# Second block's mixing in another order, and key scores directly behind their query

**Profiler page.** How to read it: one execution, slowest core, us unless ns; L and a number is a source line. 1 busy time by engine, 2 the same in 40 slices (tenths; PEclk the granted TensorE clock), 3 DMA queues, 4 the chain that set the end, 5 groups by cost and what they waited for, 6 DMA issues and landing times.

```text
span 2378.4 us, 25810 instructions
## 1 busy us (share of the span) xinstructions
PE 1973.8 (83%) x8464; PEld 1295.8 (54%) x8464; DVE 1527.1 (64%) x3656; ACT 671.6 (28%) x1245; POOL 1234.6 (52%) x828
## 2 busy tenths in 40 slices
PE   7999999999998669887777777796598887777776
PEld 6889988789987554443323333485554433233232
DVE  6442126421136669887888776567598887888776
ACT  6644446544446222111011100254212110110100
POOL 6758868578861336555444444121455554444441
PEclk9999999999999779999999999897799999999999
DMA  5435544345562269999999999641599999999996
GB/s 175 158 116 197 184 145 168 124 159 185 185 220 89 89 253 405 421 420 421 421 421 421 421 420 422 264 148 68 195 398 421 420 421 421 421 421 421 421 421 276
DMA packets 118012, 700.21 MB, mean 294 GB/s; under 512 B 13968, under 2 KB 13968, under 8 KB 51856
## 3 DMA queue, kind: packets, MB, share of 16 engines
q0 software_dynamic: 73728, 536.90, 54.6%
q1 hardware_dynamic: 44176, 161.96, 19.7%
HBM read 697.76 MB, written 1.05 MB: 294 GB/s over the span
## 4 chain that ended last, share of the span: by engine, by line
PE 39%; DMA 38%; DVE 15%; issue 3%; ACT 3%; POOL 2%; DVEq 0%; SPq 0%; POOLq 0%; ACTq 0%
PE ps L635 38%; DMA late_row<-in_table,arena 21%; DMA arena<-in_table,arena 15%; DVE arena L2242 2%; DMA row_sb<-in_table,arena 2%; DVE late_row L2242 2%; DVE diag L2252 1%; POOL w_split L1159 1%; DVE arena L1964 1%; ACT arena L1485 1%; ACT w_split L1285 1%; DVE row_sb L2242 0%; PE ps L667 0%; DVE arena L2208 0%; POOL arena L1245 0%
## 5 line engine op out<-in xcount | busy, mean ns | idle before, releaser
L1159 POOL TENSOR_TENSOR w_split<-raw,w_split 128x1024 fp32r<-128x1024 f32 x260 | 630.3, 2447 | 377.1 <-ACT w_split L1285 375.7
L635 PE MATMUL ps<-late_row,diag 128*128 128x512 f32 x1000 | 471.8, 615 | 127.0 <-DVE diag L2252 127.0
L635 PE MATMUL ps<-arena,diag 128*128 128x512 f32 x888 | 437.4, 637 | 123.3 <-DVE diag L2252 123.2
L635 PE MATMUL ps<-hT_hi,w_split 128*128 128x256 f32 x2624 | 508.2, 291 | 28.7 <-POOL w_split L1159 23.9
L635 PEld LDWEIGHTS ps<-hT_hi,w_split 128*128 128x128 f32 x2624 | 423.5, 195 | 38.9 <-issue 27.7
L1245 POOL DMA_INDIRECT late_row<-in_table,arena x250 | 286.3, 1145 | 304.0 <-PE ps L635 285.6
L1245 POOL DMA_INDIRECT arena<-in_table,arena x222 | 249.6, 1124 | 326.5 <-PE ps L635 272.2
L635 PEld LDWEIGHTS ps<-late_row,diag 128*128 128x128 f32 x1000 | 185.3, 194 | 403.7 <-DVE diag L2252 214.4
L635 PE MATMUL ps<-hT_lo,w_split 128*128 128x256 f32 x1312 | 376.5, 287 | 0.0
L635 PEld LDWEIGHTS ps<-arena,diag 128*128 128x128 f32 x888 | 169.9, 200 | 373.1 <-DVE diag L2252 198.4
L2242 DVE CUSTOM_DVE_ANT_0 late_row<-late_row,x_res 128x1024 f32<-128x1024 f32 x250 | 308.6, 1240 | 100.2 <-DMA late_row<-in_table,arena 100.1
(11 more groups left out here) (253 smaller groups left out, 1840.5 us busy)
## 6 DMA issues: line engine op xcount, KB each, us to landing
raw<-in_stream SPq DMA_DIRECT2D x288, 512.0 KB
row_sb<-in_row SPq DMA_DIRECT2D x2, 2306.5 KB, 11.0
late_row<-in_table,arena POOLq DMA_INDIRECT x250, 30.5
arena<-in_table,arena POOLq DMA_INDIRECT x222, 30.5
arena<-in_sub SPq DMA_DIRECT2D x2, 1024.0 KB, 10.6
arena<-in_small SPq DMA_DIRECT2D x2, 640.0 KB, 8.6
x_res<-in_x SPq DMA_DIRECT2D x1, 1024.0 KB, 5.7
out_x<-x_res SPq DMA_DIRECT2D x2, 512.0 KB
```

Source lines behind the costliest of these rows:

```text
L635: ins = nc.tensor.matmul(o, lhsT, rhs, start=start, stop=stop)
L1159: pool.tensor_tensor(w_lo[pair], raw[:, at % raws, :], w_hi[pair].bitcast(F32), ALU.subtract).then_inc(lo_ready, 1)
```

**Old kernel.**

| | before |
|---|---|
| three runs | 2378.75, 2380.55, 2380.61 us (median 2380.55) |
| the profiled execution | 2380.22 us, of it span 2378.4 us |
| busy share of the span | TensorE 83%, VectorE 64%, GpSimd 52%, ScalarE 28% |
| mean granted TensorE clock | 0.946 |
| mean rate of DMA | 294 GB/s |
| chain that ended last | TensorE 39%, DMA 38%, VectorE 15% |

**Reference program.**

```python
proj = x @ w_in[l]
(sc_b, sc_c, sc_h, m_cq, m_ckv, m_kr, cf_a, cf_g, sw_q, sw_k, sw_v) = jnp.split(proj, pts, axis=-1)
y_sc = short_conv_mixer(sc_b, sc_c, sc_h, ...)    # gb * conv3(gc * h)
y_mla = mla_attention(m_cq, m_ckv, m_kr, ...)     # 4 causal heads with rope
y_cf = conformer_conv(cf_a, cf_g, ...)            # silu(layer_norm(conv31(a * sigmoid(gate)) + b))
y_sw = swa_sink_attention(sw_q, sw_k, sw_v, ...)  # 4 heads, window 128, sinks
mix = jnp.concatenate([y_sc, y_mla, y_cf, y_sw], axis=-1)
mix = rms_norm_2(...)                             # over each of 16 groups of 64
h = layer_norm(ALPHA * x + mix @ w_out[l], ln1_g[l], ln1_b[l])
x = layer_norm(ALPHA * h + peer_ffn(h, ...), ln2_g[l], ln2_b[l])
```

**Change tried.**

- In TensorE's list the third part of the short convolution (`scb`) is projected ahead of the window attention, the group means of the short convolution come inside it, and the long convolution's transposes and the first output product come ahead of MLA's attention. The output products run in the order SC, SW, CF, MLA (CF was last); w_out's chunks are packed in that order.
- In VectorE's list all 31 taps of the long convolution are done by the time the short convolution is done; they ended behind MLA's output before. VectorE also splits chunks 22 and 23, which GpSimd split.
- ScalarE's list follows, with three activations on one column (`tried`) ahead of functions that need another table.
- `layer_norm` gives way to `norm_by_tile`: the first half's sums and statistics are taken for both tiles, then each tile's second half, and each tile gets its own root.
- The second head's key scores come directly behind its query; before, they stood behind the first half of the third query. ScalarE empties them before it splits the next chunk.
- At the layer's end, the subtraction of the mean comes ahead of the wait for the root.

The diff, cut to its core:

```diff
-DVE_LOW = range(8, 22)
+DVE_LOW = range(8, 24)
...
-    p += [(n, "act", 0) for n in ("uq0", "uq1", "kv0", "kv1")] + [("sch", "dve", 2)]
-    p += [(f"wT{h}", "act", 0) for h in range(AH)]
+    p += [(n, "act", 0) for n in ("uq0", "uq1", "kv0", "kv1")] + [("sch", "dve", 2), ("scb", "act", 2)]
+    p += [(n, "act", 0) for n in ("wT0", "wT1", "wT2", "scn", "wT3")]
     p += [(f"kT{h}", "act", 0) for h in range(AH)]
-    p += [("scb", "act", 2)] + [(f"ms{h}", "dve", 0) for h in range(AH)]
-    p += [("scn", "act", 0), ("mTw", "dve", 0)]
-    p += [(f"pT{h}", "act", 0) for h in range(AH)]
-    p += [("cvT", "act", 0), ("mTm", "dve", 0), ("mTc", "dve", 0)]
+    p += [(f"ms{h}", "dve", 0) for h in range(AH)]
+    p += [(n, "act", 0) for n in ("cvT", "pT0", "pT1", "pT2")] + [("mTw", "dve", 0), ("pT3", "act", 0)]
+    p += [("mTc", "dve", 0), ("mTm", "dve", 0)]
...
-                def attend(k0, name, values, sums):
+                def attend(k0, name, values, sums, between):
...
+                        if h in between:
+                            between[h]()
...
+                def group_means():
+                    b = open_bank(pe, B, "scn")
+                    pe.wait_ge(sc_squared, 1)
+                    for k in range(2):
+                        w.mm(b[:, k * SEQ:(k + 1) * SEQ], group_mean, sc_sq[:, k, :], True, True, bank_full if k else None)
+
...
+                project("scb")
+                attend(0, "wT", lambda s, h: mtok[:, s, 384 + 64 * (h // 2):448 + 64 * (h // 2)], acc[1], {2: group_means})
...
-                project("scb")
...
-                mix_transposes("mTw", SW, 1)
-                attend(AH, "pT", lambda s, h: vtok[:, s, h, :], acc[3])
-                pe.wait_ge(sc_ready, 1)
-                mix_out(0, SC)
...
+                pe.wait_ge(sc_ready, 1)
+                mix_out(0, SC)
+                attend(AH, "pT", lambda s, h: vtok[:, s, h, :], acc[3], {2: lambda: mix_transposes("mTw", SW, 1)})
+                after_emptied(pe, B, "mTw")
+                mix_out(0, SW)
                 pe.wait_ge(outs_read, 2)
                 mix_out(1, SC)
-                after_emptied(pe, B, "mTw")
-                mix_out(0, SW)
-                mix_transposes("mTm", MLA, 2)
+                mix_transposes("mTc", CF, 2)
                 mix_out(1, SW)
+                mix_transposes("mTm", MLA, 3)
+                after_emptied(pe, B, "mTc")
+                mix_out(0, CF)
                 after_emptied(pe, B, "mTm")
                 mix_out(0, MLA)
-                mix_transposes("mTc", CF, 3)
+                mix_out(1, CF)
                 mix_out(1, MLA)
-                after_emptied(pe, B, "mTc")
-                mix_out(0, CF)
-                mix_out(1, CF)
...
-                query(1, 0)
-                query(1, 1)
-                for h in range(2, HEADS_FIRST):
+                for h in range(1, HEADS_FIRST):
                     query(h, 0)
-                    key_scores(h - 1)
                     query(h, 1)
-                key_scores(HEADS_FIRST - 1)
+                    key_scores(h)
...
+                A(tried[1], eps2[:, 0:1], ACT.Silu)
                 act.wait_ge(cfg_ready, 1)
                 A(mix2[:, :, 512:768], cvt, ACT.Silu).then_inc(cfmix_ready, 1)
-                root(4, std_x2[:, :, 8:12], ss_x2[:, :, 8:12], 1.0 / 64, eps2)
...
+                A(tried[2], eps2[:, 0:1], ACT.Sqrt)
+                root(3, std_x2[:, :, 8:12], ss_x2[:, :, 8:12], 1.0 / 64, eps2)
+                w.one(N2_MIX + 5)
+                root(4, std_x2[:, :, 4:8], ss_x2[:, :, 4:8], 1.0 / 64, eps2)
+                mix_high("mTc", CF)
...
                 empty_query(1)
+                empty_scores(1)
                 query_high_part(2, 1)
                 gate_exp(0)
-                empty_scores(1)
...
+                def norm_by_tile(step):
+
+                    half = [slice(c * 512, (c + 1) * 512) for c in range(2)]
+                    for t in range(TT):
+                        dve.wait_ge(out_full, 3 + t)
+                        step(V.scalar_tensor_tensor(out=hpre[:, t, half[0]], in0=x_res[:, t, half[0]], scalar=ALPHA,
+                                                    in1=acc[2 * t], op0=ALU.mult, op1=ALU.add))
+                    step.settle()
+                    for t in range(TT):
+                        step(V.bn_stats(bn[:, t, 0, :], hpre[:, t, half[0]]))
+                    for t in range(TT):
+                        dve.wait_ge(out_full, 5 + t)
+                        step(V.scalar_tensor_tensor(out=hpre[:, t, half[1]], in0=x_res[:, t, half[1]], scalar=ALPHA,
+                                                    in1=acc[2 * t + 1], op0=ALU.mult, op1=ALU.add))
+                        step.settle()
+                        step(V.bn_stats(bn[:, t, 1, :], hpre[:, t, half[1]]))
+                        step.settle()
+                        step(V.bn_aggr(mv[:, t, :], bn[:, t].rearrange("p c s -> p (c s)")))
+                        step.settle()
+                        dve.sem_inc(ms_ready, 1)
+                    for t in range(TT):
+                        step(V.scalar_tensor_tensor(out=hpre[:, t, :], in0=hpre[:, t, :], scalar=mv[:, t, 0:1],
+                                                    in1=par("ln1_g"), op0=ALU.subtract, op1=ALU.mult))
+                        dve.wait_ge(std_ready, 6 + t)
+                        step(V.reciprocal(rstd_l[:, t:t + 1], std_l[:, t:t + 1]))
+                        step.settle()
+                        V.scalar_tensor_tensor(out=x_res[:, t, :], in0=hpre[:, t, :], scalar=rstd_l[:, t:t + 1],
+                                               in1=par("ln1_b"), op0=ALU.mult, op1=ALU.add).then_inc(rows_ready, 1)
...
-                long_conv(11, 13)
+                long_conv(11, 20)
                 for k in range(AH):
                     biased(k)
-                low_part(14)
-                long_conv(13, 15)
-                low_part(15)
-                long_conv(15, 16)
+                for c in range(14, 18):
+                    low_part(c)
+                long_conv(20, 27)
                 dve.wait_ge(exp_ready, AH)
                 b = take_bank(dve, B, "sch")
                 V.tensor_tensor(scu[:, :, SC_K - 1:], b.rearrange("p (k t) -> p k t", k=2), scc,
                                 ALU.mult).then_inc(emptied["dve"], 1)
-                low_part(16)
+                after_emptied(dve, B, "sch")
+                conv(scy, scu, SC_K, col("sc_w"), None, range(SC_K))
+                after_emptied(dve, B, "scb")
+                step.settle()
+                V.tensor_tensor(scy, scy, scb, ALU.mult).then_inc(conv_ready, 1)
+                long_conv(27, CF_K)
+                step.settle()
+                dve.sem_inc(conv_ready, 1)
+                low_part(18)
+
+
+                after_emptied(dve, B, "scn")
+                step(V.reciprocal(sc_std, sc_std))
+                step.settle()
+                V.tensor_tensor(scy, scy, sc_std, ALU.mult).then_inc(sc_normed, 1)
                 dve.wait_ge(out_full, 1)
-                step.settle()
                 attended(acc[1], 0, SW)
                 dve.wait_ge(rope_ready, 1)
                 mean_squares(SW)
-                low_part(17)
-                after_emptied(dve, B, "sch")
-                conv(scy, scu, SC_K, col("sc_w"), None, range(SC_K))
-                normed_group(SW, 2)
-                after_emptied(dve, B, "scb")
-                step.settle()
-                V.tensor_tensor(scy, scy, scb, ALU.mult).then_inc(conv_ready, 1)
+                mix_low(None, SC)
                 for k in range(AH, 2 * AH):
                     biased(k)
-                long_conv(16, 20)
-                low_part(18)
-
-
-                after_emptied(dve, B, "scn")
-                step(V.reciprocal(sc_std, sc_std))
-                step.settle()
-                V.tensor_tensor(scy, scy, sc_std, ALU.mult).then_inc(sc_normed, 1)
+                normed_group(SW, 2)
+                low_part(19)
+                after_emptied(dve, B, "cvT")
+
+
+                for t in range(TT):
+                    step(V.bn_stats(bn[:, t, 0, :], cvt[:, t, :]))
+                step.settle()
+                for t in range(TT):
+                    step(V.bn_aggr(mv[:, t, :], bn[:, t, 0, :]))
+                step.settle()
+                dve.sem_inc(ms_ready, 1)
+                low_part(20)
+                low_part(21)
                 mix_low("mTw", SW)
-                low_part(19)
-                long_conv(20, 24)
-                mix_low(None, SC)
-
-
+                dve.wait_ge(std_ready, 3)
+                step(V.reciprocal(rstd_l, std_l))
+                step.settle()
+                for t in range(TT):
+                    step(V.tensor_scalar(cvt[:, t, :], cvt[:, t, :], mv[:, t, 0:1], rstd_l[:, t:t + 1], ALU.subtract, ALU.mult))
+                step.settle()
+                step(V.tensor_tensor(cvt, cvt, under(par("cf_g"), TT), ALU.mult))
```

(180 more changed lines are left out.)

30 lines of the change are left out of this document (8 added, 22 removed).

**Outcome.** Run time went down by 2.2%.

The kernel after took 2327.02 us (median of 4 runs, 2324.87 to 2330.59), the kernel before 2379.98 us (4 runs, 2378.75 to 2380.61): a ratio of 0.9776, 95% interval 0.9761 to 0.979, or 53 us less. The profiled execution of after is the slowest of its four (2330.59 us, span 2328.7 us), and 7.6 us of its span were lost ahead of the changed part: it reached the turn of MLA's query rank at 731.80 us, before at 724.25 us, and 4.8 us of that arose in the first block, which is unchanged.

A forecast was written before the change was run, and what follows sets the result against it. The prediction saw no engine full in the mixing, with DMA engines filled by later fetches, so an earlier first fetch shortens each layer. About 16.5 us a layer, 33 us over two, gave 2380.5 to 2347 us, range 2328 to 2366.

The forecast's parts named there:

- TensorE's waits in the mixing: Second block's mixing, before the row fetches: 9 us of 23.7 us of TensorE's waiting were to go per layer.
- the layer norm's tail: Layer norm ending the mixing: nearly 2 us a layer were to go, as the first half's statistics are taken early.
- the routing's wait: Second head's routing: VectorE's 11.7 us standstill was to go with key scores ahead, counted as 5 to 6 us a layer.
- the products themselves stay: Mixing: TensorE's products were taken to remain as they were, so the forecast gave them no gain.
- four of TensorE's waits: In 730 to 920 us: ScalarE's copies 6.5 us, long convolution 5.8, norm behind it 4.6, layer norm 6.8.
- Fills the softmax waits: Mixing: projection and output products were to fill TensorE's softmax waits, as part of the 9 us a layer.
- The way to a slower time: Mixing: VectorE, late for the projections, makes TensorE wait longer than it gains; 2390 us, slower given 0.05.
- The nine taps ahead of the first score biases: VectorE's list in the mixing: with two more weight splits, these convolution taps might make VectorE late for the projections.

**Why the direction was right and the size was wrong.**

The forecast was faster, 2347 us with 2328 to 2366 us as the range; the kernel took 2327.02 us, 53 us less than before and 1 us below the range. The forecast had 16.5 us a layer: 9 for TensorE's waits in the mixing, 2 for the layer norm's tail, 5 to 6 for the routing's wait.

**Main cause, shown.** Most of the gain of 53 us lies in the mixing ahead of the row fetches, 47 of the 57 us that the two layers gained in the traces. The largest part that one move gave by itself is VectorE's: the long convolution's taps stood behind MLA's scores, where they held up the convolution's norm and the last products. With the taps done earlier and nothing else changed, the kernel took 2355.73 us, 24 us less than before (ratio 0.9898, 0.9881 to 0.9915).

**The step that failed: "the products themselves stay".** For the mixing the sum had 9 us a layer, taken without a count from four of TensorE's waits, 23.7 us (6.8 us of them the layer norm's, behind the last output product), and nothing else. From the turn of MLA's query rank to the last output product the two layers of before took 98.0 us each, and 77.2 and 74.5 us after, so 20.8 and 23.5 us went. The three of the four waits that lie in this stretch fell from 16.9 to 7.2 us, so the 9 came out nearly as forecast, if by luck. The sum lacked two other terms. TensorE's remaining idle time, which the four waits left out, fell from 5.1 to 1.0 and 1.7 us. And the products did not stay, the largest miss: the same 400 matmuls took 76.0 us at a granted clock of 0.81, and 69.0 and 65.6 us at 0.91 and 0.98, which is 7.0 and 10.4 us a layer. Pairs of 512-column matmuls behind the last norm's wait of 4.62 us show it: 1.05 us at first, with the granted clock at 0.50 (1.2 GHz), and 0.62 us later in the same stretch, at 1.00 (2.4 GHz). These terms say where TensorE's time went; which move set it free is what the other paragraphs measure.

**How much of the clock is time.** With 57 useless matmuls put into TensorE's waits of the kernel before, and no wait removed, the granted clock rose from 0.81 to 0.91 and the kernel took 2371.07 us, 8 us less. So the clock has a worth of its own. But the convolution's transposes came no earlier, because VectorE set them: the waits and the clock are not to be added in full, and how much of the 7.0 and 10.4 us became time in the changed kernel no run shows. The Trainium skill, in "TensorE: Matmul & The Clock Gate", Part 1 (The HAM clock gate), says that TensorE's clock runs at 1.2 or 2.4 GHz by how busy the engine has been; this trace agrees, with 1.05 us behind a wait and 0.62 us later for the same kind of pair.

**TensorE's order, right in kind.** "Fills the softmax waits" was right: with the short convolution's first product alone put back behind MLA's attention the changed kernel took 2336.71 us (ratio 0.9818 against 0.9776), 10 us more. In the change it runs while MLA's exponentials are made. But the other moves did not pay by themselves. On top of the early taps (2355.73 us), the convolution's norm ahead of MLA's brought nothing that the runs can tell from zero (2357.98 us), and the third projection ahead of the window attention on top of that nothing again (2360.27 us): TensorE's freed time turned into 6.3 us of waiting for VectorE's biases, 3.7 us for ScalarE's root between the exponentials and the copies, and 2.8 us for MLA's sums. Whether the product alone, on top of the taps, would have paid was not tried.

**The layer norm's tail.** Nearly 2 us a layer were forecast; TensorE's wait for the normed rows fell from 6.33 to 5.12 us, so 1.2; no run had this part alone.

**The routing's wait.** Cause right, size too high. VectorE stood still for 11.7 us ahead of the second head's routing, and 5 to 6 us a layer were counted. With the key scores alone moved, the kernel took 2370.34 us, 9 us less (ratio 0.9962), or 4.5 a layer. Even that is not all the wait's: 2.9 us of the gain in its trace lie in the second layer's mixing, which was not edited, at a higher granted clock (0.84 against 0.81). From the first fetch to the layer's end the five kernels without this move took 677.6 to 680.4 us and the three with it 674.5 to 676.3 us, on average 3.3 us less. So the wait went whole and its 11.7 us did not come back whole. The prediction's reasons for that, that the fetches were partly running and that TensorE had the third query to finish, were not tried.

**The way to a slower time** did not open. The nine taps ahead of the first score biases fell into 6.17 us of VectorE's idle time, of which 0.21 us is left, and the first bias came 7.9 us after the start of the mixing in both kernels.

**What stays open.** 24, 9 and 10 us, for the taps and the key scores added alone and the product undone alone, make 43 of 53 us, if they add, which no run shows; the layer norm adds 2 to 3 by the trace. Some 7 us are not isolated, or 12 if in place of the taps' 24 us one takes the 20 us of the kernel with early taps, norm and projection (ratio 0.9918). The traces point at ScalarE's order: with the root between the exponentials and the copies, MLA's attention ended 57 us after the start of the mixing (in the kernel with early taps, norm and projection), and in the changed kernel after 54 us with a 4.7 us product inside. That order was not tried by itself, and neither were the two weight splits that VectorE took over nor the earlier subtraction at the layer's end.

**What to carry to other kernels.**

Where work passes between engines, follow the chain and ask which engine's list holds it, rather than add up one engine's waits: moving VectorE's work out of the chain was worth more than the TensorE wait that pointed to it, and work moved ahead in TensorE's list brought nothing that the times show while VectorE or ScalarE still set the pace. Price the matmuls of a stretch with gaps at the clock that its rows show, since closing the gaps also shortens them. And test moves both ways, added alone and undone alone: two moves added on top of the early taps showed no gain, and one undone in the full change cost 10 us. What each of the others would cost when undone is not known.

**What the runs showed of the hardware.**

Matmuls whose results nobody reads, put into TensorE's waits, made the kernel 8 us faster: no wait was removed, and the granted clock of the mixing rose from 0.81 to 0.91.

VectorE's two scalings of 128x256 in the convolution's layer norm took 2.88 us before and 0.73 us after. Before, they started at 802.62 us, GpSimd's 2.40 us weight split at 802.63 us, and the longest single one of the four in the program took 2.56 us; after, all four took 0.41 us, with no split at that time. The Trainium skill, in "SBUF — State Buffer", section "Who interferes with whom", says that a scalar operation of VectorE can take the ports that it shares with GpSimd, and that the loser waits for the other's whole instruction; the 2.56 us beside the split's 2.40 us agree with that. That is 2 us a layer on the norm's chain, which no run isolated. In the kernel with early taps and the norm ahead all four took 0.41 us too, and its time was no lower than with the early taps alone, where the longest still took 2.56 us.
